# Interleaving the exponentials and the head output of an mLSTM stage with the next head's projections

## Chip, cores and metric

The kernel runs on all 8 cores of one Trainium2 chip. Each core computes two of the 16 sequences; nothing is exchanged between cores. The metric is the device time of the slowest core in microseconds (us). The engines are called by the profile's names: PE (TensorE), PEld (its weight loads), DVE (VectorE), ACT (ScalarE), POOL (GpSimd) and SP (SyncE).

## What is computed

One encoder layer. After an adaLN-modulated RMSNorm, an input projection feeds two branches, an mLSTM matrix memory (4 heads of 256) and a forgetting attention (16 heads of 64), which are gated, merged and projected; then a gated MLP with a causal convolution of width 3. The change lies in the mLSTM branch alone. Its reference, cut down:

```python
def step(carry, chunk):            # per head, chunks along the sequence
    C, n, m = carry
    ...
    s = jnp.einsum("bhtd,bhsd->bhts", q_, k_) * d_intra
    num = (jnp.einsum("bhts,bhse->bhte", s, v_)
           + d_inter[..., None] * jnp.einsum("bhtd,bhde->bhte", q_, C))
    den = jnp.sum(s, axis=-1) + d_inter * jnp.einsum("bhtd,bhd->bht", q_, n)
    h = num / jnp.maximum(jnp.abs(den), jnp.exp(-m_t))[..., None]
    ...
    C_new = decay[..., None, None] * C + jnp.einsum("bhs,bhsd,bhse->bhde", w, k_, v_)
...
hm = rms_norm(hm, mlstm_norm_w[l].reshape(MLSTM_HEADS, MLSTM_HEAD_DIM))
```

## The kernel before

The kernel is one straight program per core, built by a helper class. `P.op(engine, instructions, reads, writes)` appends instructions to one engine's list and puts ahead of them waits on the other engines' semaphores, worked out from the names of the buffers read and written. Each engine runs its own list strictly as written. `P.barrier()` makes every engine wait for all work issued so far. All matmuls, ACT and DVE instructions go through this helper, so the profile gives them one line (L199), and they are told apart by their tiles.

A sequence is 2048 positions, 16 blocks (`NB`) of 128. For each of the 2 sequences the stages are: norm to `hT`; gates; mLSTM (lines 421 to 585); attention; gating of the mLSTM output; merge; output projection with the second norm; MLP. PSUM has 8 banks, `bk0` to `bk7`.

The mLSTM stage loops over 4 heads. Per head, in program order:

1. Five small f32 matmuls (`Grow`, `sel`) broadcast the gate row into `Gbc` through banks 6 and 7; DVE copies them out and ACT forms three small rows of `sta`.
2. Projections: 16 slots for q and k (2 halves x 4 tiles each, 8 matmuls of 128x512 a slot, banks 4 and 5 in turn, one ACT eviction a slot into `qT` or `kT`), then 8 slots for v (16 matmuls of 128x256 a slot, evicted to `vA`).
3. 32 PE transposes of `kT`, copied by DVE to `ktm`.
4. 32 exponentials of 128x128 on ACT: `DTa` and `Eba`, one of each per block.
5. Scores k times q on PE into banks 0 to 3; DVE multiplies each by `DTa` (`tmpS`) and by the mask (`STb`), then `qT` by `Eba` (two of 128x2048), then makes `vwa`, the weighted v, in 16 instructions. A barrier.
6. The recurrence over 16 blocks: `upd` (2 matmuls, the state's update), the output `bk<-vA,STb` and `bk<-Cb,qT` (3 matmuls), two DVE instructions for the state `Cf`, an ACT copy `Cb` of it, a DVE copy of the output to `oS` (f32), and an ACT square with sum into `junk`.
7. The head output: nine small instructions on the 16 denominators and sums of squares (`sta`), then for each block an ACT scaling (`hmtm`), 2 PE transposes and a DVE copy to `hmT`. A barrier.

The buffers of steps 1 to 5 and those of 6 and 7 share memory, which the barriers guard. The weights of the next head are fetched by POOL's DMA queue at the start of a head, into two alternating sets.

The order of the work is the order of the code; nothing reschedules it. The slot of step 2 reads:

```python
mm(bk[pb][:], [(wt[:, k, c * 128:(c + 1) * 128], hT[:, k, ts_]) for k in range(KC)], [wkey] + hT_keys(t), [BK[pb]])
act(dst[:, c, ts_], bk[pb][:], AF.Identity, [BK[pb]], [dkey], scale=scl)
```

Of the kernel before, what the change touches and what calls it, by code (L numbers as in the profile page):

```python
# [143 lines left out]
def build_program(nseq=2, stop_after=99, dbg=None, fox_limit=99):  # L144
# [38 lines left out]
    with contextlib.ExitStack() as st0:  # L183
# [171 lines left out]
        for b in range(nseq):  # L355
# [57 lines left out]
            with contextlib.ExitStack() as st2:  # L413
# [7 lines left out]
                with contextlib.ExitStack() as st:  # L421
                    qT = SB(st, "qT", [128, 2, S], BF16)
                    ktm = SB(st, "ktm", [128, NB, 256], BF16)
                    vA = SB(st, "vA", [128, NB, 258], BF16)
                    STb = SB(st, "STb", [128, S], BF16)
                    Cf = SB(st, "Cf", [128, 2, 257], F32)
                    Cb = [SB(st, f"Cb{i}", [128, 2, 258], BF16) for i in range(2)]
                    sta = SB(st, "sta", [128, 10, 16], F32)
# [4 lines left out]
                    wv_ = [SB(st, f"wv{i}", [128, KC, 256], BF16) for i in range(2)]  # L433

# [6 lines left out]
                    vwa = SB(st, "vwa", [128, NB, 258], BF16)  # L441
                    P.op("dve", I("memset", vA[:, :, 256:257], 1.0), (), ["vA"])
                    WALL, DCY, EXA, SS, ND, MDEN, RR, VAR, FAC, TMP = range(10)
                    for h in range(4):
# [4 lines left out]
                        with contextlib.ExitStack() as sp:  # L449
                            kT = SB(sp, "kT", [128, 2, S], BF16)  # L450
                            Gbc = SB(sp, "Gbc", [128, S + 1], F32)
                            DTa = SB(sp, "DTa", [128, S], F32)
                            Eba = SB(sp, "Eba", [128, S], F32)
                            tmpS = [SB(sp, f"tmpS{i}", [128, 512], F32) for i in range(2)]
                            for t5 in range(5):
                                c0, c1 = t5 * 512, min(S + 1, (t5 + 1) * 512)
                                gb_ = 6 + t5 % 2
                                mm(bk[gb_][:, 0:c1 - c0], [(sel[0:4, h * 128:(h + 1) * 128], Grow[0:4, c0:c1])], ["sel", "Grow"], [BK[gb_]])
                                P.op("dve", I("tensor_copy", out=Gbc[:, c0:c1], in_=bk[gb_][:, 0:c1 - c0]), [BK[gb_]], ["Gbc"])
                            g0v = Gbc[:, 0:S].rearrange("p (j t) -> p j t", t=128)[:, :, 0]  # L460
                            gEv = Gbc[:, 1:S + 1].rearrange("p (j t) -> p j t", t=128)[:, :, 127]
                            Av = A_tm[:].rearrange("p (j h) -> p j h", h=4)[:, :, h]
                            Xv = X_tm[:].rearrange("p (j h) -> p j h", h=4)[:, :, h]
                            P.op("dve", I("tensor_tensor", out=sta[:, TMP, :], in0=Av, in1=gEv, op=ALU.subtract), ["A_tm", "Gbc"], ["staT"])
                            act(sta[:, WALL, :], sta[:, TMP, :], AF.Exp, ["staT"], ["staW"])
                            P.op("dve", I("tensor_tensor", out=sta[:, ND, :], in0=g0v, in1=gEv, op=ALU.subtract), ["Gbc"], ["staN"])
                            act(sta[:, DCY, :], sta[:, ND, :], AF.Exp, ["staN"], ["staD"])
                            act(sta[:, EXA, :], Xv, AF.Exp, ["X_tm"], ["staE"])
                            M4L = int(os.environ.get("M4L", "99"))
                            if M4L <= 1:  # L470
                                P.barrier()
                                continue
                            pj = 0
                            for (wt, wkey, dst, dkey, scl) in ((wq, wqk, qT, "qT", 1.0 / 16), (wk, wkk, kT, "kT", 1.0)):
                                for c in range(2):
                                    for t in range(4):
                                        ts_ = slice(t * 512, (t + 1) * 512)
                                        pb = 4 + pj % 2
                                        pj += 1
                                        mm(bk[pb][:], [(wt[:, k, c * 128:(c + 1) * 128], hT[:, k, ts_]) for k in range(KC)], [wkey] + hT_keys(t), [BK[pb]])  # L480
                                        act(dst[:, c, ts_], bk[pb][:], AF.Identity, [BK[pb]], [dkey], scale=scl)
                            for j2 in range(NB // 2):
                                pb = 4 + pj % 2
                                pj += 1
                                for jj in range(2):
                                    j = j2 * 2 + jj
                                    mm(bk[pb][:, jj * 256:(jj + 1) * 256], [(hT[:, k, j * 128:(j + 1) * 128], wv[:, k, :]) for k in range(KC)],
                                       [wvk, f"hT{j}"], [BK[pb]])
                                act(vA[:, j2 * 2:j2 * 2 + 2, 0:256], bk[pb][:].rearrange("p (j c) -> p j c", c=256), AF.Identity, [BK[pb]], ["vA"])
# [43 lines left out]
                        if M4L <= 4:  # L533
                            continue
# [406 lines left out]
```

How the kernel before makes its waits and increments, by code:

```python
    def _emit_waits(self, eng, deps):  # L69
        for k, v in deps.items():
            if self.waited[eng].get(k, 0) >= v:
                continue
            self.waited[eng][k] = v
            sem = self.sem[k]
            self.q[eng].append(lambda e, sem=sem, v=v: e.wait_ge(sem, v))
# [8 lines left out]
    def op(self, eng, fns, reads=(), writes=()):  # L84
        if not isinstance(fns, (list, tuple)):
            fns = [fns]
        self._emit_waits(eng, self._deps(eng, reads, writes))
        sem = self.sem[eng]
        self.cnt[eng] += 1
        n = self.cnt[eng]
        for f in fns[:-1]:
            self.q[eng].append(f)
        last = fns[-1]
        self.q[eng].append(lambda e, last=last, sem=sem: last(e).then_inc(sem, 1))
        self._mark(eng, n, reads, writes)
        return n
# [1 line left out]
    def dma(self, qeng, out, in_, semkey, reads=(), writes=()):  # L98
        self.dma_sem(semkey)
        self._emit_waits(qeng, self._deps(None, reads, writes))
        sem = self.sem[semkey]
        self.cnt[semkey] += 16
        v = self.cnt[semkey]
        self.q[qeng].append(lambda e, out=out, in_=in_, sem=sem: e.dma_start(out=out, in_=in_).then_inc(sem, 16))
        self._mark(semkey, v, reads, writes)
        return v
```

## Time and profile before

| | |
|---|---|
| median of 3 runs | 5115.25 us (5115.11 to 5230.19) |
| profiled execution, its own time | 5111.24 us |
| its span, slowest core (core 7) | 5109.7 us |
| spans of the 8 cores | 5085.2 to 5109.7 us |
| mean granted TensorE clock, core 7 | 0.870 |
| busy: PE, DVE, ACT | 3621.6, 2315.5, 2239.7 us |

The profile was taken on core 7, and times in its rows count from the start of the span. "Granted clock" is TensorE's clock as a share of full speed: 1.00 is 2.4 GHz and 0.50 is 1.2 GHz. In brackets a row gives the time that the engine had been idle before the instruction, and what released it. A duration that stands for several instructions (x8) reaches from the first's start to the last's end.

### The profile page before, as it was taken

What the parts mean: (1) busy time and instruction counts of PE and PEld (TensorE: products, weight loads), DVE (VectorE), ACT (ScalarE), POOL (GpSimd) and SP (SyncE); (2) the same over time, 40 slices, a digit from 0 to 9 for tenths busy, and PEclk for the clock granted to TensorE, in tenths of its full rate; (3) what the DMA queues carried; (4) which work ended last, traced back from release to release, by engine and by line L of the source; (5) the groups of instructions that cost most, each with busy time, mean ns of one, the idle gap of its engine ahead of it and who ended that gap; (6) DMA issues with size and microseconds to landing.
All of it is one profiled execution on the core that took longest, in us unless ns stands there. A gap on an engine that the chain in (4) does not pass through costs nothing.

```text
span 5109.7 us, 64622 instructions; the slowest of 8 cores (5085.2 to 5109.7 us)
## 1 busy us (share of the span) xinstructions
PE 3621.6 (71%) x18368; PEld 1610.2 (32%) x18368; DVE 2315.5 (45%) x3126; ACT 2239.7 (44%) x4766; POOL 202.1 (4%) x245
## 2 busy tenths in 40 slices
PE   2566646778778953788756666477777798557878
PEld 1333313333333421333323333133333343223333
DVE  1333354545442243656633334554545323447474
ACT  1433334666551122635542444266666311247272
POOL 0000000000000000000000000000000000010000
PEclk7677769999999976999977777699999998779999
DMA  7300011010013225533232000211000331264342
GB/s 134 57 13 13 1 13 14 8 14 8 2 17 50 34 87 103 67 75 67 42 120 26 13 13 1 18 12 12 8 8 1 50 50 38 91 98 55 91 55 66
DMA packets 261324, 209.77 MB, mean 41 GB/s; under 512 B 75002, under 2 KB 230778, under 8 KB 260990
## 3 DMA queue, kind: packets, MB, share of 16 engines
q0 software_dynamic: 230464, 120.80, 18.6%
q1 hardware_dynamic: 30526, 84.85, 5.1%
q8 instruction: 170, 2.79, 0.2%
q14 instruction: 164, 1.34, 0.1%
HBM read 292.05 MB, written 33.55 MB: 64 GB/s over the span
## 4 chain that ended last, share of the span: by engine, by line
PE 48%; DVE 18%; ACT 15%; issue 12%; DMA 5%; DVEq 1%; ACTq 0%; POOL 0%; POOLq 0%; SPq 0%
PE bk L199 48%; ACT pT L199 4%; DVE cg L199 3%; DVE cv L199 3%; ACT cg L199 3%; DVE gT L199 2%; DMA wdn<-w_down 2%; ACT hT L199 2%; DVE kaug L199 2%; ACT Cb L199 1%; DMA wa<-w_ada 1%; DVE qaug L199 1%; DVE x L199 1%; ACT rs L199 1%; DVE rden L199 1%
## 5 line engine op out<-in xcount | busy, mean ns | idle before, releaser
L199 ACT ACTIVATE pT<-bk 128x512 bf16<-128x512 f32 (+3 forms) x1280 | 614.6, 533 | 153.1 <-PE bk L199 140.4
L199 DVE RECIPROCAL rden<-bk 64x512 f32<-64x512 f32 x128 | 429.4, 3354 | 467.4 <-PE bk L199 466.9
L199 PE MATMUL bk<-pT,vaug 128*128 128x512 bf16 (+3 forms) x1280 | 440.4, 344 | 131.2 <-ACT pT L199 73.1
L199 PE MATMUL bk<-hT,wug 128*128 128x512 bf16 x1408 | 338.9, 384 | 245.7 <-ACT cg L199 157.3
L199 PE MATMUL bk<-qaug,kaug 128*128 128x512 bf16 (+3 forms) x1280 | 403.8, 345 | 0.4
L199 DVE SCALAR_TENSOR_TENSOR cg<-ug,convw,cg 128x512 f32<-128x512 f32 x352 | 264.4, 751 | 277.3 <-ACT cg L199 258.6
L199 PE MATMUL bk<-wdn,gT 128*128 128x512 bf16 x1408 | 313.6, 387 | 41.9 <-DVE gT L199 41.9
L199 PE MATMUL bk<-hT,wuv 128*128 128x512 bf16 x1408 | 337.2, 383 | 0.0
L199 PE MATMUL bk<-hT,wq 128*128 128x512 bf16 x1024 | 257.2, 407 | 98.0 <-DVE qaug L199 50.9
L199 PE MATMUL bk<-wv,hT 128*128 128x128 bf16 (+1 forms) x3072 | 273.5, 236 | 45.5 <-DVE kaug L199 6.9
L199 PEld LDWEIGHTS bk<-pT,vaug 128*128 128x128 bf16 x1280 | 122.2, 96 | 492.9 <-issue 492.9
L199 DVE SCALAR_TENSOR_TENSOR cv<-uv,convw,cv 128x512 f32<-128x512 f32 x352 | 263.3, 748 | 24.3 <-ACT cv L199 4.9
L199 PEld LDWEIGHTS bk<-hT,wug 128*128 128x128 bf16 x1408 | 128.2, 98 | 452.7 <-issue 324.2
L199 PEld LDWEIGHTS bk<-wv,hT 128*128 128x128 bf16 x3072 | 213.4, 97 | 108.0 <-issue 95.8
L199 PE MATMUL bk<-hT,wk 128*128 128x512 bf16 x1024 | 232.6, 379 | 7.9 <-DVE qaug L199 3.9
L199 ACT ACTIVATE ug<-bk 128x512 f32<-128x512 f32 x176 | 105.2, 597 | 268.9 <-PE bk L199 256.8
L199 ACT ACTIVATE cg<-bk,convb,convw 128x512 f32<-128x512 f32 x176 | 136.7, 777 | 196.6 <-DVE gT L199 196.6
L199 PE MATMUL bk<-vwa,ktm 128*128 128x257 bf16 x256 | 81.3, 398 | 179.8 <-DVE vwa L199 179.1
L199 PEld LDWEIGHTS bk<-wdn,gT 128*128 128x128 bf16 x1408 | 139.7, 99 | 215.8 <-issue 55.9
L199 PEld LDWEIGHTS bk<-hT,wuv 128*128 128x128 bf16 x1408 | 139.1, 99 | 170.8 <-issue 8.2
L199 DVE COPY ktm<-bk 128x1024 bf16<-128x1024 bf16 x32 | 22.1, 692 | 368.5 <-PE bk L199 365.8
L199 ACT ACTIVATE sga<-bk 128x512 f32<-128x512 f32 x64 | 38.2, 597 | 318.8 <-PE bk L199 318.8
(168 smaller groups left out, 5377.1 us busy)
## 6 DMA issues: line engine op xcount, KB each, us to landing
wug<-w_up POOLq DMA_DIRECT2D x44, 512.0 KB, 6.2
wuv<-w_up POOLq DMA_DIRECT2D x44, 512.0 KB, 7.3
xs<-x SPq DMA_DIRECT2D x32, 512.0 KB, 3.8
xr<-x SPq DMA_DIRECT2D x32, 512.0 KB, 4.2
out<-x SPq DMA_DIRECT2D x32, 512.0 KB, 2.9
xq<-out SPq DMA_DIRECT2D x32, 512.0 KB, 4.0
out<-ot SPq DMA_DIRECT2D x32, 512.0 KB, 2.9
wa<-w_ada POOLq DMA_DIRECT2D x4, 3072.0 KB, 27.5
```

Source lines behind the costliest of these rows:

```text
L199: return lambda e: getattr(e, name)(*a, **kw)
```

## The change

The buffers `kT`, `Gbc`, `DTa`, `Eba`, `tmpS` and `oS` are allocated once for all heads, and both barriers inside the head loop are gone (one stands after the loop). Step 4 is spread over step 2: each of the 16 q and k slots issues two exponentials behind its eviction. The per-block part of step 7 (`post_block`) is put off: the 16 blocks of head h are queued in `pending_post` and issued one a slot in the q and k slots of head h + 1; the last head's are issued after the loop. `vwa` is made during the v slots. In the recurrence the DVE copy to `oS` is gone; ACT reads PSUM for the square, writes `oS` (now bf16) and copies the denominator. Keys of `vA`, `vwa`, `DTa` and `STb` are split by block or by group of four blocks.

```diff
+                    def post_block(h, j):
+                        s2 = j % 2
+                        js = slice(j * 128, (j + 1) * 128)
+                        tb = 2 + s2
+                        tp = bkb(tb)
+                        act(hmtm[s2][:], oS[:, j, :], AF.Identity, [f"oS{j}", "staFP"], [f"hmtm{s2}"], scale=sta[:, FACP, j:j + 1])
+                        P.op("pe", [I("transpose", out=tp[:, c * 128:(c + 1) * 128], in_=hmtm[s2][:, c * 128:(c + 1) * 128],
+                                      identity=ident_bf[:]) for c in range(2)], [f"hmtm{s2}", "ident_bf"], [BK[tb]])
+                        P.op("dve", I("tensor_copy", out=hmT[:, 2 * h:2 * h + 2, js], in_=tp[:, 0:256].rearrange("p (c t) -> p c t", t=128)),
+                             [BK[tb]], ["hmT"])
+
+                    pending_post = []
...
+                        exq = []
+                        for j in range(NB):
+                            js = slice(j * 128, (j + 1) * 128)
+                            jg = slice(1 + j * 128, 1 + (j + 1) * 128)
+                            exq.append((DTa[:, js], Gbc[:, jg], ["Gbc", "A_tm"], [f"DTa{j // 4}"], A_tm[:, j * 4 + h:j * 4 + h + 1]))
+                            exq.append((Eba[:, js], Gbc[:, jg], ["Gbc"], ["Eba"], Gbc[:, j * 128:j * 128 + 1]))
...
+                                    mm(bk[pb][:], [(wt[:, k, c * 128:(c + 1) * 128], hT[:, k, ts_]) for k in range(KC)], [wkey] + hT_keys(t), [BK[pb]])
+                                    act(dst[:, c, ts_], bk[pb][:], AF.Identity, [BK[pb]], [dkey], scale=scl)
+                                    for _ in range(2):
+                                        o_, i_, r_, w_, b_ = exq.pop(0)
+                                        act(o_, i_, AF.Exp, r_, w_, bias=b_, scale=-1.0)
+                                    if pending_post:
+                                        post_block(*pending_post.pop(0))
+                                    pj += 1
...
+                            act(vA[:, j2 * 2:j2 * 2 + 2, 0:256], bk[pb][:].rearrange("p (j c) -> p j c", c=256), AF.Identity, [BK[pb]],
+                                [f"vA{j2 * 2}", f"vA{j2 * 2 + 1}"])
+                            for jj in range(2):
+                                j = j2 * 2 + jj
+                                P.op("dve", I("tensor_scalar", out=vwa[:, j, 0:257], in0=vA[:, j, 0:257], scalar1=sta[:, WALL, j:j + 1], scalar2=None, op0=ALU.mult),
+                                     [f"vA{j}", "staW"], [f"vwa{j}"])
...
-                            for j in range(NB):
-                                js = slice(j * 128, (j + 1) * 128)
-                                jg = slice(1 + j * 128, 1 + (j + 1) * 128)
-                                act(DTa[:, js], Gbc[:, jg], AF.Exp, ["Gbc", "A_tm"], ["DTa"], bias=A_tm[:, j * 4 + h:j * 4 + h + 1], scale=-1.0)
-                                act(Eba[:, js], Gbc[:, jg], AF.Exp, ["Gbc"], ["Eba"], bias=Gbc[:, j * 128:j * 128 + 1], scale=-1.0)
...
-                            for j in range(NB):
-                                P.op("dve", I("tensor_scalar", out=vwa[:, j, 0:257], in0=vA[:, j, 0:257], scalar1=sta[:, WALL, j:j + 1], scalar2=None, op0=ALU.mult),
-                                     ["vA", "staW"], ["vwa"])
-                            P.barrier()
...
-                                P.op("dve", I("tensor_copy", out=oS[:, j, 0:258], in_=bk[ob][:, 0:258]), [BK[ob]], [f"oS{j}"])
-                                act(junk4[:], oS[:, j, 0:256], AF.Square, [f"oS{j}"], ["junk4", "staS"], accum_out=sta[:, SS, j:j + 1])
...
+                            act(junk4[:], bk[ob][:, 0:256], AF.Square, [BK[ob]], ["junk4", "staS"], accum_out=sta[:, SS, j:j + 1])
+                            act(oS[:, j, :], bk[ob][:, 0:256], AF.Identity, [BK[ob]], [f"oS{j}"])
+                            act(sta[:, DEN, j:j + 1], bk[ob][:, 256:257], AF.Identity, [BK[ob]], ["staDen"])
...
+                        pending_post = [(h, j) for j in range(NB)]
+                    while pending_post:
+                        post_block(*pending_post.pop(0))
+                    P.barrier()
```

On PE, at the border between the first two heads, the list of the kernel before reads as follows. `hmtm` are the head-output transposes of step 7, `Grow` is the next head's step 1, `wq`, `wk` and `wv` its projections (a number behind a name tells one buffer from its twin):

```order
L199 MATMUL bk<-ident_bf,hmtm_56 128x128 x2
L199 MATMUL bk<-ident_bf,hmtm_57 128x128 x2
L199 MATMUL bk<-Grow,sel 128x512 x4
L199 MATMUL bk<-Grow,sel 128x1
L199 MATMUL bk<-hT,wq_60 128x512 x64
L199 MATMUL bk<-hT,wk_62 128x512 x64
L199 MATMUL bk<-wv_64,hT 128x256 x128
```

And PE's list at the same border in the changed kernel:

```order
L199 MATMUL bk<-Cb_57,qT 128x257 x2
L199 MATMUL bk<-Grow,sel 128x512 x4
L199 MATMUL bk<-Grow,sel 128x1
L199 MATMUL bk<-hT,wq_63 128x512 x8
L199 MATMUL bk<-ident_bf,hmtm_59 128x128 x2
L199 MATMUL bk<-hT,wq_63 128x512 x8
L199 MATMUL bk<-ident_bf,hmtm_60 128x128 x2
```

The transposes moved from ahead of `Grow` into the projections, one pair behind each group of 8 projection matmuls.

On ACT, from the start of the second head's projections, the kernel before has (`qT`, `kT` and `vA` are evictions, `DTa` and `Eba` the exponentials):

```order
L199 ACTIVATE qT<-bk 128x512 x8
L199 ACTIVATE kT<-bk 128x512 x8
L199 ACTIVATE vA<-bk 128x2x256 x8
L199 ACTIVATE DTa<-Gbc,A_tm 128x128
L199 ACTIVATE Eba<-Gbc 128x128
```

The changed kernel has there:

```order
L199 ACTIVATE qT<-bk 128x512
L199 ACTIVATE DTa<-Gbc,A_tm 128x128
L199 ACTIVATE Eba<-Gbc 128x128
L199 ACTIVATE hmtm_59<-oS,sta 128x256
L199 ACTIVATE qT<-bk 128x512
```

The two exponentials and the scaling `hmtm` moved in between one eviction and the next.

## Rows read from the trace of the kernel before

**Rows 1.** The page, part 4: the chain that ended last, by engine.
```profile
PE 48%; DVE 18%; ACT 15%; issue 12%; DMA 5%; DVEq 1%; ACTq 0%; POOL 0%; POOLq 0%; SPq 0%
```

**Rows 2.** Busy time by stretch, core 7: the stages of the first sequence's second head.
```profile
core 7: us, PE busy (x) PEld busy (x) DVE busy (x) ACT busy (x) POOL busy (x), PEclk, DMA share, GB/s
336.10:343.40 7.30, 7.30 (x11) 2.97 (x11) 2.08 (x3) 0.00 (x0) 2.63 (x3) 0.50 0.77 95
343.40:372.60 29.20, 29.20 (x129) 12.94 (x129) 1.13 (x4) 9.39 (x18) 0.00 (x0) 0.94 0.23 31
372.60:389.10 16.50, 15.31 (x130) 11.99 (x129) 0.00 (x0) 4.78 (x8) 0.00 (x0) 1.00 0.00 1
389.10:417.20 28.10, 4.97 (x70) 4.00 (x67) 18.02 (x33) 10.04 (x33) 0.00 (x0) 0.66 0.00 1
417.20:445.20 28.00, 19.23 (x77) 7.61 (x76) 20.79 (x50) 16.79 (x46) 0.00 (x0) 0.50 0.00 1
445.20:460.00 14.80, 6.83 (x33) 2.66 (x34) 5.89 (x23) 8.15 (x20) 0.46 (x1) 0.50 0.00 1
```

**Rows 3.** Timeline (start, us, instruction, idle before), second head, between projections and recurrence.
```profile
389.07 1.06 PE L199 MATMUL bk<-ident_bf,kT 128*128 128x128 bf16 x16
389.38 0.60 ACT L199 ACTIVATE vA<-bk 128x512 bf16<-128x512 f32 x1 [1.46 <-PE bk L199]
389.79 3.10 DVE L199 COPY ktm<-bk 128x1024 bf16<-128x1024 bf16 x4 [45.03 <-PE bk L199]
389.88 0.39 ACT L199 ACTIVATE DTa<-Gbc,A_tm 128x128 f32<-128x128 f32 x1
...
399.31 0.69 DVE L199 TENSOR_TENSOR tmpS<-bk,DTa 128x512 f32<-128x512 f32 x1 [6.42 <-ACT DTa L199]
...
409.51 6.28 DVE L199 TENSOR_SCALAR vwa<-vA,sta 128x257 bf16<-128x257 bf16 x16
416.24 0.49 DVE L199 MEMSET Cf<- 128x514 f32 x1 [0.45 <-DVE vwa L199]
```

**Rows 4.** Timeline, end of the second head's recurrence to the third head's start.
```profile
443.83 0.64 PE L199 MATMUL bk<-Cb,qT 128*128 128x257 bf16 x2
...
447.76 0.91 ACT L199 ACTIVATE hmtm<-oS,sta 128x256 bf16<-128x256 f32 x2 [0.37 <-DVE sta L199]
...
448.41 0.77 PE L199 MATMUL bk<-ident_bf,hmtm 128*128 128x128 bf16 x4 [3.94 <-ACT hmtm L199]
...
459.13 3.75 PE L199 MATMUL bk<-Grow,sel 4*128 4x512 f32 x4 [0.61 <-DVE hmT L199]
```

**Rows 5.** Timeline, ACT in the q and k slots of the second head.
```profile
352.21 0.60 ACT L199 ACTIVATE qT<-bk 128x512 bf16<-128x512 f32 x1 [1.13 <-PE bk L199]
```

**Rows 6.** Timeline, ACT in the recurrence of the first head.
```profile
315.83 0.63 ACT L199 ACTIVATE Cb<-Cf 128x514 bf16<-128x514 f32 x1 [0.64 <-PE bk L199]
316.44 0.42 ACT L199 ACTIVATE junk<-oS 128x256 bf16<-128x256 f32 x1
316.76 0.19 ACT L199 ACTIVATION_READ_ACCUMULATOR junk<-oS 128x1 f32 x1
317.58 0.63 ACT L199 ACTIVATE Cb<-Cf 128x514 bf16<-128x514 f32 x1 [0.64 <-PE bk L199]
```

**Rows 7.** Timeline, a projection slot of the attention stage.
```profile
788.33 1.89 PE L199 MATMUL bk<-hT,wq 128*128 128x512 bf16 x8
790.32 0.60 ACT L199 ACTIVATE sq<-bk 128x512 bf16<-128x512 f32 x1 [0.35 <-PE bk L199]
791.16 0.38 PE L199 MATMUL bk<-sq,bdones 128*128 128x512 bf16 x1 [0.94 <-ACT sq L199]
```

**Rows 8.** Stretches and PE timeline: the MLP's up-projection, then the output projection with norm.
```profile
2300.00:2400.00 100.00, 86.20 (x392) 37.27 (x390) 63.91 (x89) 55.46 (x116) 6.98 (x8) 1.00 0.42 74
2356.73 1.89 PE L199 MATMUL bk<-hT,wug 128*128 128x512 bf16 x8 [1.44 <-ACT cg L199]
1876.00:1924.60 48.60, 27.27 (x105) 12.01 (x104) 19.45 (x34) 13.09 (x32) 0.00 (x0) 0.72 0.28 87
1919.82 1.01 PE L199 MATMUL bk<-ident_bf,xnb 128*128 128x128 bf16 x8 [5.31 <-ACT hT L199]
```

More of the change, by code:

```diff
@@ L433, in build_program @@
                     wv_ = [SB(st, f"wv{i}", [128, KC, 256], BF16) for i in range(2)]
+                    Gbc = SB(st, "Gbc", [128, S + 1], F32)
+                    DTa = SB(st, "DTa", [128, S], F32)
+                    Eba = SB(st, "Eba", [128, S], F32)
+                    tmpS = [SB(st, f"tmpS{i}", [128, 512], F32) for i in range(2)]
                     def ld_m(h):
@@ L440, in build_program @@
                     ld_m(0)
[L441 to L443 removed]
+                    P.op("dve", I("memset", vA[:, :, 256:257], 1.0), (), [f"vA{j}" for j in range(NB)])
+                    WALL, DCY, EXA, SS, ND, MDEN, RR, VAR, FAC, TMP, DEN, FACP = range(12)
+                    def post_block(h, j):
[9 more added lines that the diff above has]
+                    pending_post = []
                     for h in range(4):
@@ new lines, in build_program @@
+                        for t5 in range(5):
+                            c0, c1 = t5 * 512, min(S + 1, (t5 + 1) * 512)
+                            gb_ = 6 + t5 % 2
+                            mm(bk[gb_][:, 0:c1 - c0], [(sel[0:4, h * 128:(h + 1) * 128], Grow[0:4, c0:c1])], ["sel", "Grow"], [BK[gb_]])
+                            P.op("dve", I("tensor_copy", out=Gbc[:, c0:c1], in_=bk[gb_][:, 0:c1 - c0]), [BK[gb_]], ["Gbc"])
+                        g0v = Gbc[:, 0:S].rearrange("p (j t) -> p j t", t=128)[:, :, 0]
@@ new lines, in build_program @@
+                        while pending_post:
+                            post_block(*pending_post.pop(0))
+                        for g4 in range(4):
+                            gs = slice(g4 * 512, (g4 + 1) * 512)
+                            fns = []
+                            for jj in range(4):
+                                j = g4 * 4 + jj
+                                js = slice(j * 128, (j + 1) * 128)
+                                for c in range(2):
+                                    fns.append(I("matmul", bk[g4][:, jj * 128:(jj + 1) * 128], lhsT=kT[:, c, js], rhs=qT[:, c, js],
+                                                 start=(c == 0), stop=(c == 1)))
+                            P.op("pe", fns, ["kT", "qT"], [BK[g4]])
+                            P.op("dve", I("tensor_tensor", out=tmpS[g4 % 2][:], in0=bk[g4][:], in1=DTa[:, gs], op=ALU.mult),
+                                 [BK[g4], f"DTa{g4}"], [f"tmpS{g4 % 2}"])
+                            P.op("dve", I("tensor_tensor", out=STb[:, gs], in0=tmpS[g4 % 2][:], in1=mask4[:], op=ALU.mult),
+                                 [f"tmpS{g4 % 2}", "mask4"], [f"STb{g4}"])
@@ new lines, in build_program, with upd @@
+                        for c in range(2):
+                            P.op("dve", I("tensor_tensor", out=qT[:, c, :], in0=qT[:, c, :], in1=Eba[:], op=ALU.mult), ["qT", "Eba"], ["qT"])
+                        P.op("dve", I("memset", Cf[:], 0.0), (), ["Cf0", "Cf1"])
+                        P.op("dve", I("memset", Cb[0][:], 0.0), (), ["Cb0"])
+                        def upd(j):
+                            for c in range(2):
+                                ub = 4 + (j % 2) * 2 + c
+                                mm(bk[ub][:, 0:257], [(ktm[:, j, c * 128:(c + 1) * 128], vwa[:, j, 0:257])], ["ktm", f"vwa{j}"], [BK[ub]])
```

186 lines of the change are left out of this document (63 added, 123 removed).

## The prediction

> **What bounds the kernel now.** I read the chain of work that ended last first. PE carries 48% of it and DVE and ACT together a third [rows 1], so no single engine is the bound everywhere, and the stage that the change touches has to be priced by itself. The table of stretches does that for the second head [rows 2]: 7.3 us for the gate row, 29.2 us for the q and k projections, 16.5 us for v, 28.1 us between projections and recurrence, 28.0 us of recurrence and 14.8 us of head output, 124 us in all. The other seven heads (four a sequence, two sequences) repeat it within 3 us. In the three projection stretches PE is busy all the time and is the bound. In the 28.1 us PE has only 4.97 us of work; in the head output 6.83 of 14.8 us. Those two stretches, 43 us a head, are what the change aims at. What it uses as cover are the q and k slots, in which ACT is busy 9.39 of 29.2 us, but PE 29.20 of 29.20: there is room on ACT, none on PE.
>
> **Between projections and recurrence (every head).** Before, DVE finishes the `ktm` copies at 392.9 and waits 6.42 us for the exponentials; the first `tmpS` starts at 399.31, 10.24 us after the transposes [rows 3]. With the exponentials done in the slots, `tmpS` waits for DVE's own queue. Two `vwa` of the last v slot now stand ahead of `ktm`: they start when `vA` is evicted (389.38 + 0.60) and take 0.6 us, so `ktm` starts at 390.7 instead of 389.79, ends at 393.8, and `tmpS` starts at about 393.9: 5.4 us saved. The four pairs `tmpS`, `STb` and the two products on `qT` stay. `vwa`, 6.28 us before the recurrence plus 0.45 us for the barrier, goes under the v slots, where DVE is idle [rows 2, 3]: 6.7 us in this head, 7.3 in the first; I take 7.0. Sum 12.4 us a head, 8 heads: **-99 us**. What is late next is DVE itself, 3.1 us of `ktm` and the 10.2 us from 399.31 to 409.51 in a row, which nothing hides.
>
> **The border between heads (six borders).** Before, the last output matmul ends at 444.47 and the next head's `Grow` starts at 459.13, 14.66 us later [rows 4]. Now `Grow` stands directly behind that matmul. But its third matmul needs bank 6 back from DVE, and DVE first has to finish the small chain on `sta`. That chain took 3.3 us (444.47 to 447.76) and gets about 0.5 us longer, as it now waits for three ACT instructions in place of one DVE copy. So the first `Gbc` copy (0.7 us) starts at +3.8 us. The four `Grow` matmuls take 7.3 / 4 = 1.8 us each [rows 2]; the third would start at +3.6 and so needs that copy started by +2.9. About 0.9 us is given back, once a border. 14.7 - 0.9 is 13.8 us a border, six borders: **-83 us**. The last head of each sequence keeps its loop of 16 blocks, and its start is 0.5 us later: +1 us for both.
>
> **The slots (six heads, 96 slots).** This is the cost. PE executes its list in order. In a slot the two transposes of a head-output block stand behind the 8 projection matmuls of this slot and ahead of the 8 of the next. They wait for `hmtm`; `hmtm` stands on ACT behind this slot's two exponentials, those behind its eviction, and the eviction waits for this slot's last matmul. So nothing of the four ACT instructions overlaps with a projection matmul: everything that is moved into the slot stands in series. Priced from rows: 0.10 us from the last matmul's end to the eviction (788.33 + 1.89 to 790.32 [rows 7]); 0.50 us from an eviction's start to the next instruction's (389.38 to 389.88); 0.29 us for each exponential (32 between 389.88 and 399.2 [rows 3]), 0.58; and 0.65 us from the start of `hmtm` to its transposes (447.76 to 448.41 [rows 4]). That is 1.83 us of PE idle; the attention stage's release from ACT to PE takes 0.09 us more (0.94 us idle with one instruction of 0.60 in it [rows 7]), which makes 1.92. The transposes add 0.11 us (16 in 1.06 us are 0.056 each beyond the drain [rows 3]). A slot took 0.60 + 1.13 = 1.73 us [rows 5], its matmuls 1.89 us with the drain. The new slot is 1.89 + 1.87 + 0.11 = 3.87 us, with ends 3.83 and 3.92.
>
> Sixteen slots are 61.9 us. The clock has to be added: before, the 29.2 us held 1.5 us of low clock at their start (16 x 1.73 is 27.7; granted 0.94 [rows 2]). A slot at the low clock is 1.7 us longer. With pauses between the bursts I expect the first one or two slots to be slow, 2.5 us; ends 1.5 and 5. So 64.4 us in place of 29.2, +35.2 us a head, six heads: **+211 us**. In the first head of a sequence there is no block pending; the two exponentials end 1.2 us after the matmuls, inside the next slot's 1.73, and cost nothing. If that cover were gone they would cost what they cost here, 1.2 us a slot.
>
> **The recurrence.** A step lasts 1.75 us (315.83 to 317.58), and it is a loop of `Cf` on DVE and `Cb` on ACT. ACT's part was 0.61 + 0.32 + 0.19 us, then idle [rows 6]. Added are a 128x256 copy, by the square's spacing 0.31 to 0.42 us, and a 128x1 copy, 0.2 us by the accumulator read. That is 1.63 to 1.74 of 1.75 us. Just inside: I take 0. Removing DVE's copy gains nothing, because DVE waits for `Cb` anyway. No operation like these two stands in the trace of before; if both take 0.1 us more than their nearest rows, it is 0.1 us x 15 steps x 8 heads, +12 to +18 us; a gain is excluded by the loop. The DMAs of the weights are only issued earlier, since POOL no longer waits at a barrier, and no projection waits for one but in the first head of each sequence, as before: 0.
>
> **Sum.** -99 - 83 + 1 + 211 = +30 us. Against the profiled execution's own 5111.2 us this is 5141 us. That execution lies 4 us below the median of the runs shown, which is no more than the ends above leave open. A measurement of this kernel can tell about 2%, 102 us, from no change.
>
> **Rivals.** First, the clock (slower). With the new pauses PE works 1.8 of every 3.9 us. In the MLP stage pauses up to 1.44 us recur with a granted clock of 1.00 over 100 us; in the output projection with norm, pauses of 5.31 us after each 16 matmuls take it to 0.72 [rows 8]. A pause of 1.9 to 2.1 us lies between, nearer to the first, so I take the high clock. If it falls, a slot is 3.46 + 1.87 + 0.2 = 5.5 us. With all slots low the six heads cost 6 x (88 - 29.2) = +353 us and the result is 5283; more likely the clock goes back and forth and two slots in three are low: 16 x 4.96 = 79 us, +301 us, 5231 us. It decides once PE's pause gets longer than the clock stands; at half the slots low the result is 5205.
>
> The Trainium skill, "TensorE: Matmul & The Clock Gate", section "A second HAM failure mode: psum-queue depth-cycling", speaks for this rival: it tells of a kernel whose matmul groups at width 512 go round through PSUM banks, in which short idles between the groups make the clock go back and forth between its two levels. That is the shape of the new slots. By that rule the time would be that of this rival; the MLP rows, which have the same shape with shorter idles and do not oscillate, are why it does not get more than its chance below.
>
> Second, ACT becomes the bound of the recurrence: the two added ACT instructions exceed the slack of the step, which is 0 to 0.12 us. At 0.15 us a step, 120 steps, the result is 5159 us. It decides when the ACT instructions of a step add up to more than 1.75 us.
>
> Third, the series in the slot does not come (faster): were PE able to run the next slot's matmuls past the waiting transposes, ACT's work of a slot, 0.50 + 0.58 + 0.42 = 1.5 us, would fit under 1.73 and the +211 vanish up to 16 x 0.11 x 6 = 11 us: 4941 us. Against it stands the attention stage, where PE idles 0.94 us on `bdones` although the next projection's matmuls stand behind it with free banks [rows 7].
>
> **How the numbers follow.** The forecast, series in the slot at high clock, 0.60; the clock rival 0.22; the recurrence rival 0.12; the faster rival 0.04; that the stage changes in another way than the code says 0.02. The ends of the forecast's own terms: slot 3.83 to 3.92 (-4, +5 us), slow slots 1.5 to 5 us (-6, +15), border and middle 15% (-27, +27), recurrence (0, +18); together about 5110 to 5180. The clock rival reaches from 5205 to 5283, so the range has to take most of it: 5095 to 5262. Faster by over 2% (below 5013) is the third rival, 0.04. Slower by over 2% (above 5217) is most of the clock rival and little else, 0.21. Within 2%: 0.75.
>
> **What would show it.** Right: PE idle of 1.8 to 2.0 us ahead of each pair of `hmtm` transposes, released by ACT `hmtm`, 96 pairs; q and k stretches of about 64 us in heads two to four and 29 to 30 in head one; `tmpS` starting about 5 us after the `kT` transposes; `Grow` directly behind the last output matmul; steps of 1.75 us. Wrong: a granted clock clearly below 0.9 in these stretches (first rival), `Cf` waiting for `Cb` with a step above 1.8 us (second), or slots near 1.8 us (third).

## The result and the profile after

The changed kernel takes 5275.2 us (median of nine executions; 5269.0 in the shortest), beside 5114.8 us for the kernel before (median of ten): a ratio of 1.0315 with a 95% interval of 1.0303 to 1.0327, **slower by 3.15%**. The forecast was 5141 us, so it is 134 us too low, and the time lies 13 us above the range. The ratios, and the times given for the experiments, leave out executions in which one half of the chip ran at a lower clock than the other, so some kernels stand with one or two times only.

The profiled execution took 5274.75 us; its longest core is core 5, with a span of 5273.2 us and a mean granted clock of 0.858 (the kernel before: 0.870 to 0.873). The chain of waits, by engine, for [rows 1]:

```profile
PE 48%; DVE 17%; ACT 15%; issue 13%; DMA 5%; ACTq 1%; DVEq 1%; POOL 0%; POOLq 0%; SPq 0%
```

It reads almost like the one before. Such shares can't show a change that swaps one series for another; the stages have to be read one by one. Busy time by stretch of core 5, with the columns of [rows 2]: q and k projections of the first head, then of the second; the second head's v projections, its middle and its recurrence; the third head's q and k projections:

```profile
core 5: us, PE busy (x) PEld busy (x) DVE busy (x) ACT busy (x) POOL busy (x), PEclk, DMA share, GB/s
217.60:248.00 30.40, 30.26 (x128) 13.17 (x129) 0.00 (x0) 17.62 (x45) 0.88 (x1) 0.91 0.82 100
...
316.40:403.20 86.80, 53.81 (x160) 18.07 (x159) 5.41 (x19) 25.59 (x67) 1.75 (x2) 0.63 0.05 7
403.20:421.20 18.00, 16.81 (x130) 12.61 (x129) 3.71 (x15) 4.18 (x7) 0.00 (x0) 0.91 0.23 29
421.20:437.50 16.30, 4.82 (x72) 4.17 (x71) 14.34 (x20) 0.60 (x1) 0.90 (x1) 0.81 0.26 33
437.50:464.10 26.60, 20.80 (x76) 7.30 (x74) 13.12 (x31) 19.92 (x75) 0.00 (x0) 0.50 0.00 1
472.60:556.90 84.30, 51.43 (x161) 17.30 (x161) 5.43 (x19) 25.59 (x67) 0.00 (x0) 0.68 0.00 0
```

The loss stands in the q and k rows of the second and third head. The stretch that took 29.2 us takes 86.8 and 84.3 us, where 64.4 were forecast; over heads two to four of both sequences and all 8 cores it is 83.7 us on average (79.0 to 87.0), beside 29.5 before. PE is busy 53.8 and 51.4 us in it with work that took 29.2 us before, and the granted clock is 0.63 and 0.68, where it was 0.94. The first head, which has no head output pending, takes 30.4 us at 0.91. The v projections behind such a stretch take 18.0 us in place of 16.5, at 0.91 in place of 1.00. The middle has shrunk from 28.1 us to 16.3, and the head output of 14.8 us is gone as a stretch of its own.

**Inside the slots.** The timeline of PE at the start of the second head's q projections; the number in brackets is the idle time before the instruction and what ended it:

```profile
316.27 3.60 PE L199 MATMUL bk<-hT,wq 128*128 128x512 bf16 x8
321.68 0.37 PE L199 MATMUL bk<-ident_bf,hmtm 128*128 128x128 bf16 x2 [1.81 <-ACT hmtm L199]
321.85 3.62 PE L199 MATMUL bk<-hT,wq 128*128 128x512 bf16 x8
327.34 0.27 PE L199 MATMUL bk<-ident_bf,hmtm 128*128 128x128 bf16 x2 [1.87 <-ACT hmtm L199]
327.46 1.89 PE L199 MATMUL bk<-hT,wq 128*128 128x512 bf16 x8
331.43 0.27 PE L199 MATMUL bk<-ident_bf,hmtm 128*128 128x128 bf16 x2 [2.08 <-ACT hmtm L199]
331.69 2.94 PE L199 MATMUL bk<-hT,wq 128*128 128x512 bf16 x8
336.71 0.37 PE L199 MATMUL bk<-ident_bf,hmtm 128*128 128x128 bf16 x2 [2.08 <-ACT hmtm L199]
336.87 3.62 PE L199 MATMUL bk<-hT,wq 128*128 128x512 bf16 x8
```

Read the durations of the groups of eight: 3.60 and 3.62 us at the low clock, 1.89 at the high one in the third slot, as the forecast had it; then 2.94 (the clock falls within the group) and 3.62 again. Read the brackets: 1.81 and 1.87 us before the first two pairs of transposes, as forecast, but 2.08 from the third pair on (2.02 to 2.23 in a few later ones). The clock rises in the third slot, falls in the fourth and goes back and forth to the end of the stretch. ACT in one of these slots:

```profile
334.78 0.60 ACT L199 ACTIVATE qT<-bk 128x512 bf16<-128x512 f32 x1 [3.71 <-PE bk L199]
335.27 0.39 ACT L199 ACTIVATE DTa<-Gbc,A_tm 128x128 f32<-128x128 f32 x1
335.57 0.39 ACT L199 ACTIVATE Eba<-Gbc 128x128 f32<-128x128 f32 x1
335.86 0.49 ACT L199 ACTIVATE hmtm<-oS,sta 128x256 bf16<-128x256 bf16 x1
```

From the eviction to `hmtm` it is 0.49 + 0.30 + 0.29 = 1.08 us, the 0.50 + 0.58 that the forecast took from [rows 3]. ACT is not what got longer. From the start of `hmtm` to the transposes it is 335.86 to 336.71, 0.85 us, where the border before showed 0.65 [rows 4]. Over the whole program, on the page:

```profile
L199 PE MATMUL bk<-ident_bf,hmtm 128*128 128x128 bf16 x256 | 42.7, 261 | 214.8 <-ACT hmtm L199 206.7
```

That is 206.7 us of PE idle for `hmtm`, in 100 waits.

**The middle.** Timeline of PE and DVE, second head, for [rows 3]:

```profile
421.22 1.06 PE L199 MATMUL bk<-ident_bf,kT 128*128 128x128 bf16 x16
422.58 3.10 DVE L199 COPY ktm<-bk 128x1024 bf16<-128x1024 bf16 x4
425.60 0.68 DVE L199 TENSOR_TENSOR tmpS<-bk,DTa 128x512 f32<-128x512 f32 x1
...
431.18 4.68 DVE L199 TENSOR_TENSOR qT<-qT,Eba 128x2048 bf16<-128x2048 bf16 x2
435.92 0.49 DVE L199 MEMSET Cf<- 128x514 f32 x1
...
437.20 0.38 PE L199 MATMUL bk<-vA,STb 128*128 128x257 bf16 x1 [10.16 <-DVE Cb L199]
```

The last row is the first step's output matmul. In the kernel before it is this one:

```profile
417.42 0.37 PE L199 MATMUL bk<-vA,STb 128*128 128x257 bf16 x1
```

`tmpS` starts 4.38 us after the transposes, without a wait, where it was 10.24; and behind the products on `qT` comes the memset at once, no `vwa` and no barrier.

**The border.** Timeline of PE and DVE, for [rows 4]:

```profile
463.58 0.64 PE L199 MATMUL bk<-Cb,qT 128*128 128x257 bf16 x2
464.15 3.78 PE L199 MATMUL bk<-Grow,sel 4*128 4x512 f32 x4
467.76 1.49 DVE L199 COPY Gbc<-bk 128x512 f32<-128x512 f32 x2
468.60 2.04 PE L199 MATMUL bk<-Grow,sel 4*128 4x512 f32 x2 [0.67 <-DVE Gbc L199]
```

`Grow` stands directly behind the last output matmul. Its second pair waits 0.67 us for a bank that DVE hands back after its chain on `sta`.

**The recurrence.** Timeline of ACT, one step, for [rows 6]:

```profile
441.25 0.63 ACT L199 ACTIVATE Cb<-Cf 128x514 bf16<-128x514 f32 x1 [0.44 <-DVE Cf L199]
441.79 0.36 ACT L199 ACTIVATE junk<-bk 128x256 bf16<-128x256 f32 x1
442.05 0.19 ACT L199 ACTIVATION_READ_ACCUMULATOR junk<-bk 128x1 f32 x1
442.15 0.37 ACT L199 ACTIVATE oS<-bk 128x256 bf16<-128x256 f32 x1
442.41 0.17 ACT L199 ACTIVATE sta<-bk 128x1 f32<-128x1 f32 x1
443.03 0.63 ACT L199 ACTIVATE Cb<-Cf 128x514 bf16<-128x514 f32 x1 [0.45 <-DVE Cf L199]
```

The step is 441.25 to 443.03, 1.78 us, beside 1.75 before, and ACT still stands idle 0.45 us in it: the two added instructions fit. From the first output matmul on `STb` to the start of the last one on `Cb` the whole recurrence takes 26.4 us (437.20 to 463.58), as it did before (417.42 to 443.83).

### The profile page after: what moved, and what is told of

It reads as the page before. It is cut to its first block, busy times and chain, and to the rows that moved or that the text cites. A ratio compares the mean times of both kernels' runs of the same rounds, so it can differ in the third digit from the quotient of the medians.

```text
span 5273.2 us, 64292 instructions; the slowest of 8 cores (5242.9 to 5273.2 us)
## 1 busy us (share of the span) xinstructions
PE 3744.0 (71%) x18368; PEld 1628.2 (31%) x18368; DVE 2254.4 (43%) x2998; ACT 2261.6 (43%) x5022; POOL 202.2 (4%) x245
## 4 chain that ended last, share of the span: by engine, by line
PE 48%; DVE 17%; ACT 15%; issue 13%; DMA 5%; ACTq 1%; DVEq 1%; POOL 0%; POOLq 0%; SPq 0%
PE bk L199 48%; ACT pT L199 3%; DVE cg L199 3%; DVE cv L199 2%; ACT cg L199 2%; DVE gT L199 2%; DMA wdn<-w_down 2%; DVE kaug L199 2%; ACT hT L199 1%; ACT Cb L199 1%; DMA wa<-w_ada 1%; DVE Cf L199 1%; DVE qaug L199 1%; DVE x L199 1%; ACT rs L199 1%
## 5 line engine op out<-in xcount | busy, mean ns | idle before, releaser
L199 PE MATMUL bk<-hT,wq 128*128 128x512 bf16 x1024 | 302.2, 451 | 99.9 <-DVE qaug L199 52.0
L199 PE MATMUL bk<-hT,wk 128*128 128x512 bf16 x1024 | 300.7, 449 | 8.2 <-DVE kaug L199 4.3
L199 DVE COPY hmT<-bk 128x256 bf16<-128x256 bf16 x128 | 37.3, 292 | 486.6 <-PE bk L199 485.2
L199 PE MATMUL bk<-ident_bf,hmtm 128*128 128x128 bf16 x256 | 42.7, 261 | 214.8 <-ACT hmtm L199 206.7
L199 PEld LDWEIGHTS bk<-hT,wq 128*128 128x128 bf16 x1024 | 106.9, 110 | 240.4 <-issue 169.0
```

Of the source, the lines that this page charges most:

```text
L199: return lambda e: getattr(e, name)(*a, **kw)
```

## The experiments

All but run 9 change only the code around `post_block` and the q and k slots, and start from the changed kernel unless told otherwise. "The q and k stretch" is the time from the first `wq` matmul of a head to its first `wv` matmul, averaged over the six stretches with a pending head output and over the 8 cores of the profiled execution. Three questions: is the loss the series in the slot (runs 1, 4, 6); is it the clock, and from what pause on (runs 2, 3, 5); what makes a pause of 1.87 us one of 2.08 (runs 7, 8, 9).

### 1. The scaling ahead of the slot's eviction

```diff
+    pst = pending_post.pop(0) if pending_post else None
+    if pst:
+        post_scale(*pst)          # hmtm on ACT
     mm(bk[pb][:], ...)            # 8 projection matmuls
     act(dst[:, c, ts_], bk[pb][:], ...)
     ...                           # two exponentials
-    if pending_post:
-        post_block(*pending_post.pop(0))
+    if pst:
+        post_block(*pst, scaled=True)   # transposes and copy alone
```

PE's list and all the work stay; only ACT's order changes, so that `hmtm` no longer hangs on this slot's last matmul.

> The scaling hmtm of a queued block stands on ACT ahead of the eviction in its slot, not behind the two exponentials; PE's list is the same word for word. Theory (the order on ACT puts the block in series with the projections, and the pauses take the clock): hmtm runs under the slot's matmuls, PE does not wait, a slot is 1.84 us, q and k take about 31 us in heads two to four instead of 84 to 87, granted clock there above 0.9; time 5275 - 6 x 55 = about 4947 us. Rival 1 (it is the amount of ACT work in a slot, not its place): slots stay where they are, about 5275 us. Rival 2 (transposes among projection matmuls take the clock down by themselves): no pauses but low clock, q and k about 59 us, about 5113 us.

Measured: 4964.9, 4970.4 and 4978.1 us; ratio to the kernel before 0.9678 (0.9616 to 0.9740). PE, core 6, second head's q projections:

```profile
332.05 1.89 PE L199 MATMUL bk<-hT,wq 128*128 128x512 bf16 x8
334.09 0.27 PE L199 MATMUL bk<-ident_bf,hmtm 128*128 128x128 bf16 x2 [0.15 <-PE bk L199]
334.22 1.89 PE L199 MATMUL bk<-hT,wq 128*128 128x512 bf16 x8
336.02 0.27 PE L199 MATMUL bk<-ident_bf,hmtm 128*128 128x128 bf16 x2
```

The pause is gone, and a slot takes 2.08 us on average (the 13 slots from 323.63 to 350.63; the one that begins at 332.05 takes 2.17) instead of 4.1 to 5.9. The q and k stretch is 34.6 us, and the mean clock of the cores is 0.885 to 0.887, where it was 0.858 to 0.865. PE waits for `hmtm` 9.2 us in the whole program, where it was 206.7. **So the series in the slot, and nothing else of the change, makes it slow**: without it the same work beats the kernel before by 3.2% and the changed one by 5.8%. (The executions of the kernel before that this ratio is taken against spread from 5113.6 to 5163.0 us; against the 5114.8 us above the gain is 2.8%.) The result is some 24 us above the expected 4947 us: a slot is 2.08 us on average where 1.84 was reckoned, and 96 slots by 0.24 us is 23 us. Part of that stands as a small idle before some of the pairs, which the trace puts down to PE itself, and which run 8 returns to.

### 2. The scaling ahead of the two exponentials

```diff
     act(dst[:, c, ts_], bk[pb][:], ...)
+    if pst:
+        post_scale(*pst)
     for _ in range(2):
         ...
```

The series stays, shorter by two exponentials.

> Order on ACT in a slot: eviction, hmtm, then both exponentials. The same work, in which PE still waits for the eviction and hmtm, but not for the exponentials. Theory: pause 2.08 - 0.58 = 1.50 us, near the 1.44 us that the MLP stage bears at full clock, so the clock stays at 1.00 after the first slots; slot 3.48 us, q and k 58 us, time about 5110 us. Rival (the clock goes back and forth with any pause of this kind): two slots in three low, about 4.7 us a slot, q and k 76 us, about 5220 us. Rival (amount of ACT work): about 5275 us.

Measured: 5115.7 and 5114.9 us. PE, core 6, second head's q projections (the releaser is inferred, and names the instruction behind `hmtm`):

```profile
339.43 0.27 PE L199 MATMUL bk<-ident_bf,hmtm 128*128 128x128 bf16 x2 [1.50 <-ACT DTa L199]
339.56 1.89 PE L199 MATMUL bk<-hT,wq 128*128 128x512 bf16 x8
342.95 0.27 PE L199 MATMUL bk<-ident_bf,hmtm 128*128 128x128 bf16 x2 [1.50 <-ACT DTa L199]
```

2.08 less the two exponentials' 0.58 is the 1.50 us seen (the first two blocks of this head have 1.23 and 1.29). Saved pauses are 96 x 0.58 = 56 us, but the kernel is 160 us faster than the changed one: the other 104 us are the clock. It is at its high level in these slots: from the third on each group of eight lasts 1.89 us, and the granted clock is 1.00 over 325 to 343 us and over 343 to 370 us, where the changed kernel has 0.69 and 0.63 (its core 5). The q and k stretch is 58.6 us for 83.7, and the v projections behind it are back at 16.5 us for 18.1, the same average: 6 x (25.1 + 1.6) is 160 us.

### 3. The scaling between the two exponentials

```diff
-    for _ in range(2):
+    for _ in range(1):
         ...
+    if pst:
+        post_scale(*pst)
+    for _ in range(1):
+        ...
```

> Order on ACT in a slot: eviction, one exponential, hmtm, the other exponential. Pause 1.79 us, between the two. If the clock falls only because the pause is as long as 2.08 us: slot 3.77 us at full clock, q and k 63 us, about 5138 us. If it falls already here: two slots in three low, q and k about 80 us, about 5240 us. With e2 and the changed kernel this gives three pauses in one kernel and shows where between them the clock is lost.

Measured: 5141.0 us, once. On core 5 the pause is 1.79 us from the third block on (1.73 to 1.95 in a few; 1.52 and 1.58 in the first two blocks), each group of eight from there on takes 1.89 us, and the granted clock is 1.00 in the same two stretches. The q and k stretch is 63.8 us. One exponential more than in run 2 costs 26 us, and 96 x 0.29 is 28: in series, with next to nothing lost to the clock. The second exponential costs 134 us, of which 28 are pause.

### 4. The head output put back at its own head's end

```diff
-    pending_post = [(h, j) for j in range(NB)]
+    for j in range(NB):
+        post_block(h, j)
```

The exponentials stay in the slots, and so does all the rest of the change.

> Head output is issued at the end of its own head again, the rest of the change stays (exponentials in the slots, vwa under v, no barriers, recurrence on ACT). Theory: no transposes in the slots, so no pauses; q and k 29 to 30 us; only the term between projections and recurrence is left, 8 x 12.4 us: 5115 - 99 = about 5016 us. Rival (the exponentials in the slots cost something as well, 1.2 us a slot): 5016 + 128 x 1.2 = about 5170 us.

Measured: 5019.3, 5019.7 and 5016.5 us; ratio 0.9771 (0.9709 to 0.9832), for an expected 5016. The mean, 5018.5, is 96 us below the 5114.8 us of the kernel before: this part alone carries the saving forecast for the middle, -99. The q and k stretch is 29.7 us, as before (29.5): the exponentials in the slots cost nothing as long as nothing on PE stands behind them. Run 1 is on average 47 us faster than this one, where the head output's move was to save 83: its slots of 2.08 us exceed 1.73 us by 0.35, and 96 of them give back 34 us.

### 5. More work for PE in the slot

```diff
     mm(bk[pb][:], ...)
+    if pending_post:
+        mm(bk[0][:], [(wt[:, k, c * 128:(c + 1) * 128], hT[:, k, ts_]) for k in range(2)], ...)
```

Two more matmuls of the same shape stand behind the eight, in a bank that nobody reads at that time. Their output is not used.

> The changed kernel with two more matmuls of 128x512 into an unused bank in each slot that carries a queued block, behind the 8 projection matmuls and ahead of the transposes: 192 matmuls of work more, which nothing reads. ACT's order and PE's wait for hmtm are untouched, so the series in the slot stays as long as it was; only PE's pause shrinks from 2.08 to about 1.65 us. Theory (the clock falls because of the length of PE's pause, and this is a cost apart from the series): clock at 1.00 after the first slots, slot 4.07 us, q and k 68 us instead of 84 to 87, time 5275 - 6 x 18 = about 5167 us, so more work is faster. Rival (the clock is lost for another reason, such as the wait on ACT or the low share of PE work in the stretch as a whole): unchanged or slower by up to 96 x 0.4, 5275 to 5315 us.

Measured: 5154.0 us, once. PE, core 0:

```profile
338.09 2.32 PE L199 MATMUL bk<-hT,wq 128*128 128x512 bf16 x10
341.96 0.27 PE L199 MATMUL bk<-ident_bf,hmtm 128*128 128x128 bf16 x2 [1.55 <-ACT hmtm L199]
342.07 2.32 PE L199 MATMUL bk<-hT,wq 128*128 128x512 bf16 x10
```

192 matmuls were added, and the kernel is 121 us faster than the changed one. The pause is 1.55 us in place of 2.08, and the clock stays: it is 1.00 in the two stretches named in run 2, and the q and k stretch is 65.4 us. Of the 0.53 us the added matmuls fill 0.43 (2.32 for 1.89). The other 0.1 comes from a side effect of the edit: the added matmuls wait for PE's own earlier write of bank 0, so the planner leaves out PE's own wait ahead of the transposes (run 7 tells what such a wait costs). The series is thus 0.1 us shorter a slot, 10 us in all. No theory in which only the length of the series counts gives the other 111 us.

### 6. The transposes one slot later

```diff
+    late = prev_pst
+    prev_pst = pending_post.pop(0) if pending_post else None
     mm(bk[pb][:], ...)
+    if late:
+        post_block(*late, scaled=True)
     ...
-    if pending_post:
-        post_block(*pending_post.pop(0))
+    if prev_pst:
+        post_scale(*prev_pst)
```

ACT's order stays that of the changed kernel; now it is PE's list that changes.

> ACT's list as in the changed kernel (hmtm behind both exponentials), but PE's two transposes of a block stand one slot later, behind the next slot's 8 projection matmuls. If it is PE's wait in front of the next slot's matmuls that costs, and not the place of hmtm as such, this is as good as moving hmtm: slots about 2.0 us (the moved hmtm kernel showed 1.93 to 2.17), q and k 34 to 36 us, about 4965 us. If late hmtm costs by itself: between 4965 and 5275 us.

Measured: 4966.7, 4971.1 and 5001.5 us; ratio 0.9735 (0.9675 to 0.9794), expected 4965. The loop of run 1 is cut at its other side, with the same result: the q and k stretch is 34.6 us in both. ACT's work in the slot was never too much; only its place between two things of PE was.

### 7. The decisive wait last

In the changed kernel a wait is emitted for each semaphore in the order in which the planner finds the dependencies: for the transposes first ACT's (`hmtm`), then PE's own and DVE's (the bank `tb`, written and read two blocks earlier, both long met). For the first two blocks of a head the bank's waits were already made by earlier instructions, and PE waits for ACT alone. These are the two pauses of 1.81 and 1.87 us.

```diff
     act(hmtm[s2][:], oS[:, j, :], ...)
+    P._emit_waits("pe", P._deps("pe", [], [BK[tb]]))
     P.op("pe", [I("transpose", ...) ...], [f"hmtm{s2}", "ident_bf"], [BK[tb]])
```

The same three waits are on PE, with ACT's last.

> The changed kernel with nothing moved but the order of three waits in front of each pair of hmtm transposes on PE. From the third block on PE waits there for ACT, then for itself, then for DVE, and the last two have long been met; the pauses of the first two blocks of a head, which wait for ACT alone, were 1.81 and 1.87 us, all later ones 2.08. Now the two met waits stand ahead and ACT's last. Theory (each met wait that stands behind the decisive one costs about 0.1 us, and this took the pause over the point at which the clock is lost): pauses 1.87 us, full clock after the first slots, slot 3.86 us, q and k 64 us, about 5148 us, where the forecast had it. Rival (the 0.2 us come from something else, such as the bank or the DVE copy): pauses stay at 2.08 and the time at 5275 us.

Measured: 5163.1 and 5204.5 us; ratio 1.0104 (0.9992 to 1.0217), so the time alone does not tell it from the kernel before, but both times are well below 5275. What follows is from the execution of 5163.1 us. PE, core 4, the pairs of the first four slots of the second head:

```profile
322.62 0.37 PE L199 MATMUL bk<-ident_bf,hmtm 128*128 128x128 bf16 x2 [1.81 <-ACT hmtm L199]
...
328.28 0.27 PE L199 MATMUL bk<-ident_bf,hmtm 128*128 128x128 bf16 x2 [1.87 <-ACT hmtm L199]
...
332.16 0.27 PE L199 MATMUL bk<-ident_bf,hmtm 128*128 128x128 bf16 x2 [1.87 <-ACT hmtm L199]
...
336.87 0.37 PE L199 MATMUL bk<-ident_bf,hmtm 128*128 128x128 bf16 x2 [1.87 <-ACT hmtm L199]
```

The pauses are 1.87 us now from the second block on (1.81 in the first): the two waits that had long been met cost 0.21 us behind the decisive one, and nothing that shows ahead of it. That explains the step at the third block. The clock is kept for the most part (0.884 to 0.888 for the cores), not all of it: the last pair above is at the low clock (0.37 us), and the granted clock is 0.76 over 325 to 343 us, then 1.00 over 343 to 370. In this head the clock still falls in the fourth and fifth slot, whose groups take 2.59 and 3.50 us, behind pauses of 1.87; then it rises, and each later group takes 1.89. So the longer pause of the changed kernel is not what makes the clock fall the first time; with it the clock does not stay up afterwards. The q and k stretch is 66.3 us for 83.7. The saving in pauses is 84 x 0.21 = 18 us (14 blocks a head); the gain in time is 112 us.

### 8. The same order of waits in run 1

```diff
     if not scaled:
         post_scale(h, j)
+    P._emit_waits("pe", P._deps("pe", [], [BK[tb]]))
```

> The same order of waits on top of the kernel with hmtm ahead of the eviction. There PE hardly waits any more, but slots are 1.93 to 2.17 us where 1.84 was expected. If the met waits behind ACT's make up the difference: 0.1 us a slot, about 4955 us. If it is something between transposes and projections itself: 4965 us, no change.

Measured: 4967.3 and 4963.7 us, ratio 0.9679 (0.9593 to 0.9764). The time does not tell it from run 1 (4964.9 to 4978.1 us), but the trace does. PE, core 2:

```profile
326.86 1.89 PE L199 MATMUL bk<-hT,wq 128*128 128x512 bf16 x8
...
328.90 1.89 PE L199 MATMUL bk<-hT,wq 128*128 128x512 bf16 x8
...
330.74 1.89 PE L199 MATMUL bk<-hT,wq 128*128 128x512 bf16 x8
```

These slots take 2.04 and 1.84 us, and 1.96 on average over the 13 from 322.84 to 348.34, where run 1 has 2.08. The q and k stretch is 33.2 us for 34.6, shorter on each of the 8 cores: 0.09 us a slot, 9 us in all, close to the 10 us that the expectation gave to the waits. So they make up about half of what run 1 has above 1.84 us a slot. The rest, about 0.1 us, stays open.

### 9. Each engine's own wait first, everywhere

```diff
-        for k, v in deps.items():
+        for k, v in sorted(deps.items(), key=lambda d: d[0] != eng):
```

On top of run 1, for all operations of the program: if own waits are always met early, this takes them from behind the decisive ones.

> The kernel with hmtm ahead of the eviction, and in the whole program every engine's wait on itself is put ahead of its waits on others. The work and all waits are the same. If a met wait behind the decisive one costs about 0.1 us wherever the chain passes it, some hundred such places on the chain (64 attention projections a sequence, the recurrence's 16 steps a head) give 10 to 50 us: 4915 to 4955 us. If most of them lie off the chain: 4965 us.

A miss: 5085.9 us, once, where 4915 to 4965 was expected. In the profiled execution cores 4 to 7, whose mean clock (0.885 to 0.887) is that of run 1, take 5033 to 5050 us, where the same cores of run 1 took 4942 to 4963: some 90 us more. The attention stage shows where. Run 1, core 7:

```profile
L199 PE MATMUL bk<-pT,vaug 128*128 128x512 bf16 (+3 forms) x1280 | 440.4, 344 | 132.1 <-ACT pT L199 73.7 <-DVE hfT L199 9.0 <-PE bk L199 1.8
```

And this run, core 7:

```profile
L199 PE MATMUL bk<-pT,vaug 128*128 128x512 bf16 (+3 forms) x1280 | 446.2, 349 | 190.2 <-ACT pT L199 71.1 <-PE bk L199 66.6 <-DVE hfT L199 2.0
```

PE's idle time ahead of these matmuls grows by 58 us, and 66.6 us of it (1.8 before) end on PE's own semaphore. In this stage 1152 of the 1280 matmuls have an own wait, and it is for the work one or two places ahead on PE, so it is met late; the edit puts ACT's wait behind it, where run 7 has a met wait cost time. That reading was not tested by itself, and the rest of the loss was not traced. "Own waits first" is no rule; run 7 speaks for "what is met last goes last".

## Why the prediction was wrong

**What bounds the kernel, the middle, the border: right.** The middle was forecast at -12.4 us; from the second head's `kT` transposes to its first output matmul on `STb` it is 16.0 us (421.22 to 437.20), against 28.4 before (389.07 to 417.42): -12.4. That the figure is met to the tenth is partly luck: the earlier `tmpS` gained 5.9 us for 5.4, and the rest 6.5 for 7.0. Run 4, which has this part alone, is 96 us below the kernel before, for the -99. At the border `Grow` follows directly, and its stage takes 464.15 to 472.50, 8.35 us against 7.3: 1.05 given back, where 0.9 was forecast.

**The recurrence: right.** A step takes 1.78 us for 1.75, ACT is idle for 0.45 of it, and the recurrence as a whole is as long as before, 26.4 us. The second rival is out.

**The series in the slot: right.** PE waits for `hmtm` in each slot of six heads. The third rival, no series, is out; what it promised, 4941 us, is nearly reached in runs 1 and 8 by breaking the series. The first head's slots cost nothing, as forecast (30.4 us), and run 4 shows it for all heads.

**The step that failed is the term of the slots: the pause, and with it the clock.** It took a pause of 1.87 us between ends of 1.83 and 1.92, and then, in the first rival's words, "a pause of 1.9 to 2.1 us lies between, nearer to the first, so I take the high clock". The pause is 2.08. Each row was rightly read; the row for the last link (0.65 us from `hmtm` to its transposes [rows 4]) was that of a head's first blocks, which have no bank waits, and the slots' blocks from the third on add two met waits, 0.21 us (run 7). In itself this is 14 x 0.21 = 2.9 us a head. The rest is the clock, which the forecast took to be high after one or two slots (2.5 us in all) and which was 0.63 and 0.68 over the stretch. The forecast has PE busy 64.4 - 16 x 1.87 = 34.5 us in this stretch, measured are 53.8 and 51.4. Over its six heads core 5 has stretches of 82.3 to 87.0 us, 84.4 on average: 20.0 us a head above the forecast, 17 of them clock. The v projections behind them, which the forecast left alone, take 1.6 us more on average. Together 21.6 us a head, six heads: 130 us of the 134 missing.

**The first rival is what happened, and was given 0.22.** Its mechanism (two slots in three low) priced a stretch at 79 us, and all slots low at 88; 84.4 was measured, and hence a time above the range's end instead of 5231. The four lengths of the pause that the runs made, with PE's work else the same, show how steep it is (the pause is that of the third and later blocks; the last column holds the attention stage's `wq` and `wk` matmuls too, the same in all rows):

```
pause (us)   time (us)        q and k stretch (us)   wq + wk matmuls, busy over the program (us)
  1.50       5115 (run 2)           58.6             265.2 + 239.3 = 504.5
  1.79       5141 (run 3)           63.8             267.6 + 245.4 = 513.0
  1.87       5163 (run 7)           66.3             271.5 + 243.9 = 515.4
  2.08       5275 (changed)         83.7             302.2 + 300.7 = 602.9
```

From 1.50 to 1.87 the time rises by 48 us where the pauses alone give 96 x 0.37 = 36; from 1.87 to 2.08 by 112 us where they give 18. The 5141 us of the forecast is run 3's time: right for a pause of 1.79 us. For the pause that it reckoned with, 1.87, run 7 has 5163 us and a stretch of 66.3 us for the forecast's 64.4: even with that pause the forecast would have been 22 us low, 12 of them in the stretches. The rows that chose the high clock [rows 8] were of pauses of 1.44 us that recur unevenly in a stretch in which PE is busy 86%, where a slot here has about as much pause as work. What decides is not settled. The length of the pause and its share of the slot are not told apart: in run 5 the pause got shorter too (1.55 us) when the work grew. And run 7 shows the clock low and then high at one and the same pause.

The Trainium skill, "TensorE: Matmul & The Clock Gate", section "A second HAM failure mode: psum-queue depth-cycling", has groups at width 512 between which short idles make the clock go back and forth. The trace agrees in the changed kernel (groups of 3.62, 1.89, 2.94 and 3.62 us in a row, granted 0.63 and 0.68) and does not in runs 2 and 3, which have the same groups and banks with pauses of 1.50 and 1.79 us: there the clock stays. The section names no length of the idle; here the step from 1.87 to 2.08 us made the difference.

**The range** was drawn so as to take in most of the clock rival, but its top at 5262 stood below that rival's own end of 5283. With the pause at the upper edge of what the rows allowed, the chance of 0.22 was too small.

## What to carry to other kernels

Before work is interleaved into a stage that one engine bounds, follow the loop it closes: an instruction on the bound engine that waits for another engine's last instruction of the same slot puts that engine's whole slot in series. Issuing the other engine's part first (run 1), or the waiting part a slot later (run 6), made of a 3.2% loss a gain of about 3% with the same work. Where pauses recur on PE, price them twice, once as time and once as the clock: here the last 0.21 us of each pause cost 112 us, of which 18 were time.

## What the hardware showed that was not expected

- Semaphore waits that are already met are not free on PE when they stand behind the one that is met last: two of them took 0.21 us (pauses of 2.08 against 1.87 us, run 7), and one took 0.11 us (1.55 against 1.44, the third and second block in run 5). Ahead of it they took nothing that shows.
- Between groups of 1.89 us on PE, recurring pauses of 1.50 and 1.79 us left the clock at its high level, pauses of 1.87 us for the most part, and with pauses of 2.08 us it went back and forth, with 0.63 to 0.68 over a stretch.
- Adding 192 matmuls whose output nobody reads made the kernel 121 us faster (run 5), 111 of them because the clock stayed up.
- An engine's wait for its own semaphore is not always met early: put first everywhere, it cost some 90 us, and 66.6 us of PE's idle time ahead of one group of matmuls ended on it (run 9).
